# Sparse attention scores: the products of queries with compressed keys, once a group of four heads instead of head by head

**Trace summary.** The page is one execution under the profiler, slowest core; times in us unless marked ns, Lnnn a source line. Parts: engine busy times, 40 slices in busy tenths (PEclk is TensorE's granted clock), DMA queues, the critical chain, the costliest instruction groups (busy, mean ns, idle before and its releaser), DMA issues.

```text
span 2307.1 us, 35944 instructions
## 1 busy us (share of the span) xinstructions
PE 2272.5 (99%) x13374; PEld 2069.4 (90%) x13374; DVE 1670.8 (72%) x2057; ACT 1220.4 (53%) x1150; POOL 474.9 (21%) x430
## 2 busy tenths in 40 slices
PE   7999999999999999999999999999999999999997
PEld 6888888888888889999999999999999999999997
DVE  5544777666655555888899989897678778878775
ACT  5534555655554344666666566565544444444443
POOL 0001342000000000333456422222222222122100
PEclk9999999999999999999999999999999999999999
DMA  7755556544456656666676899898999999999982
GB/s 281 273 194 212 203 204 214 185 168 171 165 218 221 225 198 233 229 238 237 226 278 245 324 334 336 325 335 315 355 365 357 361 361 364 368 373 366 355 313 87
DMA packets 122285, 623.73 MB, mean 270 GB/s; under 512 B 12000, under 2 KB 40928, under 8 KB 61776
## 3 DMA queue, kind: packets, MB, share of 16 engines
q1 hardware_dynamic: 58752, 423.65, 49.7%
q0 software_dynamic: 25616, 156.65, 18.1%
q10 hardware_dynamic: 37824, 42.18, 5.1%
HBM read 576.29 MB, written 46.14 MB: 270 GB/s over the span
## 4 chain that ended last, share of the span: by engine, by line
PE 90%; DVE 7%; ACT 2%; issue 1%; DMA 1%; DVEq 0%; POOL 0%; ACTq 0%; SPq 0%; POOLq 0%
PE psum L1322 18%; PE psum L1273 16%; PE psum L963 10%; PE psum L965 10%; PE psum L964 10%; PE psum L1323 8%; PE psum L1274 8%; PE psum L1300 2%; DVE w_lo L1410 2%; DVE w_lo L1402 1%; PE psum L1223 1%; PE psum L1224 1%; PE psum L1225 1%; PE psum L1019 1%; ACT w_hi L579 1%
## 5 line engine op out<-in xcount | busy, mean ns | idle before, releaser
L1273 PE MATMUL psum<-h2T,w_hi 128*128 128x448 f32 x2048 | 644.6, 373 | 0.7 <-DVE w_lo L1410 0.4
L1322 PE MATMUL psum<-w_ul,w_hi 128*128 128x448 f32 x2048 | 642.7, 375 | 1.8 <-DVE w_ul L1823 1.8
L1274 PE MATMUL psum<-h2T,w_lo 128*128 128x224 f32 x2048 | 543.4, 265 | 0.0
L1323 PE MATMUL psum<-w_ul,w_lo 128*128 128x224 f32 x2048 | 539.9, 264 | 0.0
L1402 DVE TENSOR_TENSOR w_lo<-w_raw,w_hi 128x2048 fp32r<-128x2048 f32 x144 | 333.0, 2318 | 212.6 <-ACT w_hi L579 211.3
L1322 PEld LDWEIGHTS psum<-w_ul,w_hi 128*128 128x128 f32 x2048 | 384.3, 188 | 31.4 <-issue 2.6
L1273 PEld LDWEIGHTS psum<-h2T,w_hi 128*128 128x128 f32 x2048 | 383.8, 187 | 30.8 <-issue 0.8
L579 ACT ACTIVATE w_hi<-w_raw 128x2048 fp32r<-128x2048 f32 x144 | 275.7, 1915 | 255.7 <-DMA w_raw<-in_w_units 218.9
L1323 PEld LDWEIGHTS psum<-w_ul,w_lo 128*128 128x128 f32 x2048 | 390.9, 191 | 0.0
L1274 PEld LDWEIGHTS psum<-h2T,w_lo 128*128 128x128 f32 x2048 | 390.2, 191 | 0.0
L1410 DVE TENSOR_TENSOR w_lo<-raw_x,w_hi 128x2048 fp32r<-128x2048 f32 x128 | 294.1, 2300 | 77.4 <-ACT w_hi L591 75.8
(11 more groups left out here) (336 smaller groups left out, 2816.1 us busy)
## 6 DMA issues: line engine op xcount, KB each, us to landing
w_raw<-in_w_units SPq DMA_DIRECT2D x272, 1024.0 KB, 5.7
raw_x<-in_w_units SPq DMA_DIRECT2D x128, 1024.0 KB
g_tab<-tab_scratch POOLq DMA_DIRECT2D x32, 896.0 KB, 8.0
h_in<-hid_scratch POOLq DMA_DIRECT2D x64, 448.0 KB
hid_scratch<-hst ACTq DMA_DIRECT2D x32, 448.0 KB, 6.0
tab_scratch<-gate_a ACTq DMA_DIRECT2D x14, 1024.0 KB, 6.9
proj_scratch<-evac ACTq DMA_DIRECT2D x24, 512.0 KB, 4.4
x_nat<-in_x POOLq DMA_DIRECT2D x2, 2048.0 KB, 8.8
```

The lines of the kernel that those rows point to most:

```text
L1273: pe.matmul(psum[:, k % 4, 0:2 * NU].rearrange("p (a t) -> p a t", a=2), uh, h2T[:, c, :, G:S], start=c == 0, stop=False, skip_group_check ...
L1274: ins = pe.matmul(psum[:, k % 4, NU:2 * NU], ul, h2T[:, c, 0, G:S], start=False, stop=c == KC - 1, skip_group_check=True)
L1322: pe.matmul(psum[:, c, 0:2 * NU].rearrange("p (a t) -> p a t", a=2), w_hi[:, s, o:o + P], ul, start=first, stop=False, skip_group_check=True)
L1323: return pe.matmul(psum[:, c, 0:NU], w_lo[:, s, o:o + P], ul[:, 0, :], start=False, stop=False, skip_group_check=True)
```

**Starting point.**

- time, median of 3 runs: 2308.82 us (2307.72 to 2310.43)
- time of the profiled execution: 2308.78 us
- its span: 2307.1 us
- TensorE (PE) busy: 2272.5 us, 99% of the span
- VectorE (DVE) busy: 1670.8 us, 72%
- ScalarE (ACT) busy: 1220.4 us, 53%
- granted clock of TensorE, mean: 0.998
- PE's share of the chain that ended last: 90%
- first and last start of line 1100: 435.9 and 649.4 us

**Computes.**

```python
n_cmp = (S - CMP_BLOCK) // CMP_STRIDE + 1          # 15
kc = compress(grp(k_cmp), pos_k, k_w1, k_w2)       # (B, G, 15, 128)
...
s_cmp = jnp.einsum('bghsd,bgnd->bghsn', qg, kc).astype(jnp.float32) * scale
p_cmp = masked_softmax(s_cmp, cmask)
o_cmp = jnp.einsum('bghsn,bgnd->bghsd', p_cmp.astype(dtype), vc)
...
o = g[..., 0:1] * o_cmp + g[..., 1:2] * o_slc + g[..., 2:3] * o_win
```

**Modification.** The three fp32r matmuls stay where they are, head by head. The fp32 products with the compressed keys leave the loop over t; those of all four heads and both token tiles are done in one run of eight, in `scores` of head 0, after its fp32r matmuls. Their results go to eight places of 16 columns in PSUM bank 4 instead of two, and VectorE reads each head's from there.

```diff
-                    pe.matmul(out, qkT_hi[:, j, q], qkT_lo[:, NSA_HPG:NSA_HPG + 2, 0:n], start=False, stop=True, skip_group_check=True)
-                    ins = pe.matmul(psum[:, 4, S + t * 16:S + t * 16 + NCMP], q_full[:, j, q], kcT[:, ds(g * NCMP, NCMP)], start=True, stop=True, skip_group_check=True)
+                    ins = pe.matmul(out, qkT_hi[:, j, q], qkT_lo[:, NSA_HPG:NSA_HPG + 2, 0:n], start=False, stop=True, skip_group_check=True)
+                if j == 0:
+                    for head in range(NSA_HPG):
+                        for t in range(NT):
+                            o = S + (head * NT + t) * 16
+                            ins = pe.matmul(psum[:, 4, o:o + NCMP], q_full[:, head, t * P:(t + 1) * P], kcT[:, ds(g * NCMP, NCMP)], start=True, stop=True, skip_group_check=True)
                 ins.then_inc(s_done, 1)
...
-                    ins = dve.tensor_tensor_reduce(smc[:, q, t, :], psum[:, 4, S + 16 * t:S + 16 * t + NCMP], cmask[:, t, :], 1.0, -3e38,
+                    ins = dve.tensor_tensor_reduce(smc[:, q, t, :], psum[:, 4, S + 16 * (j * NT + t):S + 16 * (j * NT + t) + NCMP], cmask[:, t, :], 1.0, -3e38,
                                                    ALU.add, ALU.max, mx[:, q, t, 0:1])
```

**After the run.** Run time stayed within half a per cent, up by 0.17%.

The kernel after takes 2313.26 us (median of 22 runs, 2311.95 to 2315.26), the kernel before 2309.66 us in the runs beside it (22 runs). The ratio is 1.0017, with a 95% interval of 1.0011 to 1.0023: slower by 3.6 us, clear of noise and small. Beside the 2307.4 us forecast it is 5.9 us: 3.6 of them are the change's, 1.4 the saving that did not come, and 0.9 the kernel before, whose median was 2308.8 us in the three runs that the forecast started from.

What follows compares the result with a forecast made beforehand. TensorE was taken to set the pace where the change acts, with no product removed and no new wait. 16 saved returns from fp32 gave 2308.8 - 1.4 = 2307.4 us, range 2304.6 to 2310.4.

Steps and rivals of the forecast that it cites:

- TensorE sets the pace: Between 430 and 660 us projection matmuls and small products wait for nothing, so time moves by what TensorE saves or loses.
- the return to fp32r: fp32r matmul behind an fp32 product takes 0.32 us, not 0.23; removed between t = 0 and t = 1, saving 1.4 us.
- the run costs in head 0 about what it takes away from the others: 64 products before and after, 0.14 us each; head 0's scores signalled about 0.8 us later, other heads' about 0.3 earlier.
- no new wait would come: A 24-matmul projection unit lasts 5.5 us, VectorE's low parts come three units ahead; neither they nor later scores delay TensorE.
- The way to end slower: Small matmuls in a run cannot hide weight loads: 0.125 us each instead of 0.07, adding 3.5 us, about 2310.9 us.
- The chance of 0.89: Whole kernel: probability given to a time within 0.2% of before, against 0.07 for faster and 0.04 for slower.

**Why the prediction was wrong.**

Main cause, shown: the products of heads 2 and 3 had stood in time that TensorE had to pass anyway. In these heads `scores` stand between `values` of an earlier head (probabilities times values) and `turn` (transposes of the next probabilities). `turn` writes PSUM bank 6, which ScalarE and then VectorE must first read out, and it starts 1.84 us after the last product of `values`, with or without the small products. Taking them out of there gave nothing back; adding them to head 0, where nothing covers them, cost 1.35 us a group, of which head 1 returned 0.39. That makes 0.96 us a group and 3.84 us in the four groups, against 3.87 us measured in the trace of the stage and 3.6 us in the medians.

With 16 more products put into the wait, the kernel took 2313.8 us, and a group (63.00 us) no longer than without them (63.06). With the products of heads 2 and 3 put back, it took 2309.9 us. The kernel before with the products of heads 1, 2 and 3 left out has groups only 0.40 us shorter, what head 1's alone are worth. With the wait filled by transposes that need not wait, it fell to 2307.8 us, 1.4 us under the kernel before; but that also filled 2.5 us of waiting that the kernel before had.

Between the 1.4 us forecast as saved and the 3.87 us lost lie 5.3 us. The wait has 3.1 of them (0.39 us in 8 places), and the other 2.1 are the price of the products in a run (0.7 us lost instead of 1.4 saved).

Point by point:

- **That TensorE sets the pace, so its own work decides.** Half right. The projection's matmuls waited for nothing, before and after. But the argument took this for the whole stage. The busy share hid it: TensorE's busy time grew by 0.7 us, its stage by 3.87. In the kernel before, the first transpose of `turn` (515.95) started 0.34 us behind the last small product (515.61), where 0.14 is the usual distance, so 0.20 us were idle already. The product's recorded duration of 0.29 us leaves only 0.05 of them to be seen, and the row of these transposes, which the prediction did not show, has 0.7 us of idle time for all 32. The Trainium skill, in "Perfetto Trace Analysis", section "Tensor Engine Instruction (MATMUL, LD_WEIGHTS)", states that the end of such a record is an estimate from the instruction's size. The trace fits this: 0.29 us are recorded where the next matmul starts 0.14 us on; how the end is made it does not show.
- **That an fp32 product costs 0.14 us and the return to fp32r 0.09 us, of which 16 returns would be saved, 1.4 us.** The return does go where it was said to: the fp32r matmul of t = 1 takes 0.23 us (499.08 to 499.31) where it took 0.32. But the sum put the price of the run itself at nothing, and so this term has the wrong sign. In a run of four products (8 passes, as the profile shows each as two) TensorE took 0.81 us, in a run of eight 1.70, so each further pass takes 0.111 us and a product 0.22 instead of 0.14. That is about the 0.14 of a product between long matmuls plus the 0.09 of the matmul behind it, so nothing is saved. The likely reading, which no run isolated: a pass of 15 columns is too short to hide the next one's weight load, so someone always pays for it, be it an fp32r matmul or the next small one. The Trainium skill, in "TensorE: Matmul & The Clock Gate", section "LDWEIGHTS (loading the stationary operand)", gives a load in ns as about the columns divided by 1.2, which is an estimate of 107 ns for the 128 columns here. The 0.111 us a pass lies near it.
- **That the run costs in head 0 about what it takes away from the others.** In head 1 the two products taken away gave back 0.39 us, while two in the run take 0.44. Had heads 2 and 3 given back 0.39 us each like head 1, a group would have lost 1.35 - 3 x 0.39 = 0.18 us, 0.7 us in all. The other 3.1 us are the two heads' 0.39 us in four groups, lost to the wait.
- **That no new wait would come.** This is the step that failed, and it has the larger share. It looked at VectorE's low parts for the projection, three units ahead, and those indeed held nobody up in the stage. It did not follow the semaphores of the next block, `turn`, whose wait for the read-out of bank 6 (`o_hi`, `o_lo`) ended last: 0.57 us of standing in each of 8 places, of which the profile shows 3.3 us in all.
- **The way to end slower: small matmuls in a run cost more a pass, 2310.9 us.** Its mechanism was real and its price near (0.125 us a pass assumed, 0.111 measured), but by itself it explains about 0.7 us over the kernel before. The measured time lies beyond it, and beyond the range's upper bound of 2310.4 us, by the wait. The chance of 0.89 was given to a change within 0.2%, and the change is 0.17%, but that is the width of the band: the direction was wrong.

**What to carry to other kernels.**

Before moving work off a place, look at what stands behind it: where the next instruction waits for a chain on other engines that ends at a fixed time, the work is free there, and moving it to a place without such a wait costs its full price. Check this from start to start, against the instruction that began the chain, since a wait of a few tenths of a microsecond may not show as idle time on TensorE. And don't expect short matmuls with new weights to get cheaper in a row: what they seemed to cost their long neighbours they then cost each other.

**What the runs showed of the hardware that was not expected.**

- Fifteen columns or 128, a plain fp32 pass with new weights takes the same: 0.111 us a pass in the run of products, and four transposes of 128 columns 0.44 us (515.90 to 516.34 in the kernel whose `turn` writes bank 7 first).
- The wait for VectorE's read of bank 6 costs more when TensorE has to stand for it. Standing, TensorE started 0.36 us after VectorE's end (517.01 + 0.42 = 517.43, to 517.79), 1.84 us behind `values`. In the kernel whose `turn` writes bank 7 first, the transposes into bank 6 started 1.71 us behind (514.63 to 516.34), 0.23 us after VectorE's end (515.69 + 0.42 = 516.11), and with no gap. Why some 0.13 us differ is open.
